# One diffusion backbone layer on 8 cores: norm rows by transposes, masks made on VectorE, and branch A as a split product

### Which function is being tuned?

```python
def mixer(h, l, p, init, fourier_fn):
    ...
    h_m, finals = mlstm_bidir(qh, kh, vh, gates, init)   # masks: s <= t forward, s >= t backward
    ...
    hn = (hf - mu) * lax.rsqrt(var + LN_EPS) * p['mh_gain'][l].reshape(N_HEADS, DV)
    og = jax.nn.sigmoid(o.reshape(B, S, N_HEADS, DV).astype(jnp.float32))
    y_a = (hn * og).reshape(B, S, DM).astype(h.dtype) @ p['w_branch_a'][l]      # (.., 2048) @ (2048, 1024)
    y_b = fourier_fn(uf) @ p['w_branch_b'][l]
    merged = jax.nn.sigmoid(ga) * y_a + jax.nn.sigmoid(gb) * y_b
    return merged @ p['w_out'][l], finals

def trunk_layer(x, mod, l, p, init, fourier_fn):
    sh1, sc1, g1, sh2, sc2, g2 = jnp.split(mod, 6, axis=-1)
    h = x * (1 + sc1) + sh1
    out, finals = mixer(h, l, p, init, fourier_fn)
    x = layer_norm(ALPHA * x + g1 * out, p['ln_gain'][l, 0], p['ln_bias'][l, 0])
    h2 = x * (1 + sc2) + sh2
    a, u = jnp.split(h2 @ p['w_ffn_in'][l], 2, axis=-1)
    f = (jax.nn.silu(a) * u) @ p['w_ffn_out'][l]
    x = layer_norm(ALPHA * x + g2 * f, p['ln_gain'][l, 1], p['ln_bias'][l, 1])
    return x, finals
```

### What was edited?

- Branch A (`wa`, 8 units, contraction 2048) becomes a split product like the output projection: its units get `w_hi` and `ring_lo`, the gated heads are split into `hm_hi` and `hm_lo`, the tokens are stationary, the result (80 x 1024) is copied by ScalarE and transposed by TensorE. The output projection's units are reordered so that a unit holds four row blocks of one column half.
- The masks and the selection matrix are no longer read from HBM with the tables: VectorE compares two small index tables (`place`, `token`). The tables shrink by 949 columns of 128 fp32 (486 KB), the smalls grow by 102 (52 KB).
- Both rows of gain and bias (`ln_row`, `ln1_row`, 80 x 2048 fp32 = 655 KB each) are no longer loaded. The first norm's output is formed on ScalarE from the transposed rows and brought back to rows by 8 transposes during the FFN; the second norm's gain and bias are made rows by 8 transposes each of a broadcast column, at FFN units 7, 11 and 15. GpSimd's two operations on `z_row` go.
- The `mod2` units move: 8 to 14 come one to three places earlier in the stream and are reduced earlier, and the last (15) comes after the first FFN unit and is reduced behind the first splits of the FFN.

```diff
-among([("wf", i) for i in range(4)], {1: 8, 3: 9})
-among([("ga", 0)] + [("wb", i) for i in range(4)], {2: 10})
-among([("ga", i) for i in range(1, 4)], {1: 11})
+among([("wf", i) for i in range(4)], {0: 8, 1: 9, 3: 10})
+among([("ga", 0)] + [("wb", i) for i in range(4)], {2: 11})
+among([("ga", i) for i in range(1, 4)], {0: 12})
 MIXED = [u for h in range(H) for u in (("wv", 2 * h), ("C", h), ("wv", 2 * h + 1))]
-among(MIXED, {1: 12})
-among([("gb", i) for i in range(4)] + [("wa", i) for i in range(KD)], {1: 13, 3: 14, 4: 15})
-STREAM += [("wk_own", 0)]
+among(MIXED, {1: 13})
+WA = DM * D // P // UW
+among([("gb", i) for i in range(4)], {0: 14})
+STREAM += [("wa", i) for i in range(WA)] + [("wk_own", 0)]
...
-SPLIT = [("wout", i) for i in range(WOUT)]
+FF = WA + WOUT
+SPLIT = [("wa", i) for i in range(WA)] + [("wout", i) for i in range(WOUT)]
 SPLIT += [("ffn_in", i) for i in range(FFN_IN)] + [("ffn_out", i) for i in range(FFN_OUT)]
-STREAM += SPLIT
+G2_AT = 6
 QUARTERED = 3
+ROWS_AT = (7, 11, 15)
+among(SPLIT[WA:], {WOUT: 15})
...
-TABLES = {"ident": P, "e_l": LT * 2 * UL, "e_c": 2 * UC, "blk": 2 * DH, "mask_l": LT * 2 * TL, "mask_c": 2 * TC,
-          "esel": ST * NSEL, "chan": 2 * 3 * P}
+TABLES = {"ident": P, "e_l": LT * 2 * UL, "e_c": 2 * UC, "blk": 2 * DH, "chan": 2 * 3 * P}
+MADE = {"mask_l": LT * 2 * TL, "mask_c": 2 * TC, "esel": ST * NSEL}
 SMALLS = {"gsel": P, "cT": KD * 2, "bmod": NMOD, "gw": KD * 16, "gbias": 1, "m0row": 1, "m0b": DH, "nT": DH * KQ,
-          "gain": H * KV, "ln": 2 * KD}
+          "gain": H * KV, "place": NSEL + ST, "ln": 4 * KD}
...
+            pe.wait_ge(made_ok, 1)
...
-            pe.wait_ge(sga_read, 2)
-            pe.wait_ge(yg_ok, H)
-            for n in range(KD):
-                w = unit("wa", n)
-                wide_group(tile_out(n // 4, n % 4),
-                           [(w[:, k * P:(k + 1) * P], wide(hm, k)) for k in range(UT_)]).then_inc(unit_done, 1)
             def split_product(out, n, r, x_hi, x_lo, first, end):
                 cols = slice(r * 512, (r + 1) * 512)
                 return in_parts(out, x_hi, x_lo, w_hi[n % NS][:, cols], ring_lo[:, UNIT[SPLIT[n]] % RING, cols], first, end)
 
 
-            for n in range(WOUT):
+            def ya_transposed(half):
+                pe.wait_ge(ya_ok, half + 1)
+                for j in range(4):
+                    k = 4 * half + j
+                    ins = nc.tensor.transpose(psum[:, 4 + half, j * T:(j + 1) * T], ya[:, k * P:(k + 1) * P],
+                                              ident[0:T, 0:T])
+                ins.then_inc(yaT_done, 1)
+
+            pe.wait_ge(sga_read, 2)
+            for n in range(WA):
+                half, h = divmod(n, H)
+                if half == 0:
+                    pe.wait_ge(hm_ok, h + 1)
                 pe.wait_ge(lo_ok, n + 1)
                 for r in range(4):
-                    half_d, k = divmod(4 * n + r, KD)
-                    pe.wait_ge(mg_ok, k // 4 + 1)
-                    ins = split_product(psum[0:T, 2 + half_d, :], n, r, mg_hi[:, k, :], mg_lo[:, k, :], k == 0, k == KD - 1)
+                    k = 4 * h + r
+                    ins = split_product(psum[0:T, half, :], n, r, hm_hi[:, k, :], hm_lo[:, k, :], k == 0, k == UT_ - 1)
                 ins.then_inc(unit_done, 1)
+                if n == H:
+                    ya_transposed(0)
+
+            for n in range(WOUT):
+                k4, half = divmod(n, 2)
+                pe.wait_ge(mg_ok, k4 + 1)
+                pe.wait_ge(lo_ok, WA + n + 1)
+                for r in range(4):
+                    k = 4 * k4 + r
+                    ins = split_product(psum[0:T, 2 + half, :], WA + n, r, mg_hi[:, k, :], mg_lo[:, k, :], k == 0, k == KD - 1)
+                ins.then_inc(unit_done, 1)
+                if n == 0:
+                    pe.wait_ge(sgb_read, 1)
+                    ya_transposed(1)
...
-            pe.wait_ge(g2_ok, 1)
-            nc.tensor.transpose(psum[0:2 * KD, 6, 0:P], g2_c[:].rearrange("p g k -> p (g k)"), ident).then_inc(g2T_done, 1)
-
             def f_transposed(c):
 
                 pe.wait_ge(ff_ok, c + 1)
+                if c < 2:
+                    pe.wait_ge(x1c_ok, c + 1)
...
+            def to_rows(i):
+                if i == 0:
+                    pe.wait_ge(g2_sb_ok, 1)
+                    pe.wait_ge(st_read, 3)
+                pe.wait_ge(rows_read, i)
+                for k in range(KD):
+                    cols = x1_c[:, k, :] if i == 0 else ln[:, 1 + i, k:k + 1].broadcast_to([P, T])
+                    ins = nc.tensor.transpose(psum[0:T, 6 + k // 4, (k % 4) * P:(k % 4 + 1) * P], cols, ident)
+                ins.then_inc(rows_out, 1)
...
+                if n == G2_AT:
+                    pe.wait_ge(g2_ok, 1)
+                    nc.tensor.transpose(psum[0:2 * KD, 6, 0:P], g2_c[:].rearrange("p g k -> p (g k)"),
+                                        ident).then_inc(g2T_done, 1)
+
+                if n in ROWS_AT:
+                    to_rows(ROWS_AT.index(n))
+
+            pe.wait_ge(rows_read, 3)
...
             act.wait_ge(unit_done, USED[MIXED[-1]])
-            for n in range(WOUT + NS - 1):
-                if n == NS - 1:
-                    act.wait_ge(unit_done, USED["wa", KD - 1])
+            split_hi(0)
+            act.wait_ge(hstat_ok, 1)
+            A(hrs[:], hmv[:, :, 1], ACT.Sqrt, bias=eps_sb[0:T, :]).then_inc(hsd_ok, 1)
+            split_hi(1)
+            split_hi(2)
+            for b in range(2):
+                merge_gate("gb", sgb, (5, 7)[b], b, sgb_read)
+            for n in range(NS, FF + NS - 1):
+                if n in (6, 10):
+                    half = (6, 10).index(n)
+                    act.wait_ge(unit_done, USED["wa", 4 * half + 3])
+                    A(ya[:, half * HALF:(half + 1) * HALF], psum[0:T, half, :], ACT.Copy).then_inc(ya_ok, 1)
                 split_hi(n)
 
             act.wait_ge(stat1_ok, 1)
             A(rs1[:], mv1[:, 1:2], ACT.Sqrt, bias=eps_sb[0:T, :]).then_inc(sd1_ok, 1)
+            for b in range(2):
+                act.wait_ge(zT_read, b + 1)
+                for k in range(4 * b, 4 * b + 4):
+                    ins = A(x1_c[:, k, :], blocks(4 + b, 4, T)[:, k % 4, :], ACT.Identity, bias=ln[:, 1, k:k + 1],
+                            scale=ln[:, 0, k:k + 1])
+                ins.then_inc(x1c_ok, 1)
...
+                if done - 1 in ROWS_AT:
+                    i = ROWS_AT.index(done - 1)
+                    act.wait_ge(rows_out, i + 1)
+                    into = z_row[:] if i == 0 else ln_row[:, i - 1, :]
+                    A(into, psum[0:T, 6:8, :].rearrange("t b n -> t (b n)"), ACT.Copy,
+                      scale=ALPHA if i == 0 else 1.0).then_inc(rows_read, 1)
...
-            pool.wait_ge(unit_done, USED["wb", 0])
-            pool.dma_start(ln_row[:], ln_rows[2:4].unsqueeze(0).broadcast_to([T, 2, D])).then_inc(ln_in, 16)
...
-            pool.wait_ge(mg_ok, 2)
-            pool.dma_start(ln1_row[:], ln_rows[0:2].unsqueeze(0).broadcast_to([T, 2, D])).then_inc(ln1_in, 16)
...
-            pool.wait_ge(zT_done, 2)
-            pool.wait_ge(ln1_in, 16)
-            nc.gpsimd.tensor_tensor(z_row[:], z_row[:], ln1_row[:, 0, :], ALU.mult).then_inc(pool_step, 1)
-            step += 1
-            pool.wait_ge(pool_step, step)
-            nc.gpsimd.tensor_tensor(z_row[:], z_row[:], ln1_row[:, 1, :], ALU.add).then_inc(x1_ok, 1)
...
+            for d, (where, mask) in enumerate(((ALU.is_lt, mask_l), (ALU.is_gt, mask_l))):
+                for s in range(LT):
+                    V.tensor_scalar(mask[:, s, d, :], place[:, own[0]], token[:, s:s + 1], -1e30, where, ALU.mult)
+                V.tensor_scalar(mask_c[:, d, :], place[:, own[1]], token[:, LT:ST], -1e30, where, ALU.mult)
+            for s in range(ST):
+                ins = V.tensor_scalar(esel[:, s, :], place, token[:, s:s + 1], None, ALU.is_equal)
+            ins.then_inc(made_ok, 1)
...
-            mod_units(8, 10)
+            mod_units(8, 11)
...
-            mod_units(10, 11)
+            mod_units(11, 12)
...
-            for h in range(H):
-                v.wait_ge(hT_done, h + 1)
-                V.tensor_tensor(hm[:, h, :, :], blocks(BANK_V[h], KV, T), og[:, KV * h:KV * (h + 1), :],
-                                ALU.mult).then_inc(yg_ok, 1)
-            v.wait_ge(g1T_done, 1)
-            V.tensor_copy(g1_sb[:], psum[0:2 * KD, 6, 0:P]).then_inc(g1_sb_ok, 1)
-            mod_units(13, 14)
-
-            v.wait_ge(sga_read, 2)
-            v.wait_ge(sgb_read, 2)
-            v.wait_ge(yb_read, 2)
-            chain(V.tensor_tensor(yb[:], yb[:], sgb[:], ALU.mult))
-            mod_units(14, 16)
...
+            def gated_head(h):
+                v.wait_ge(hT_done, h + 1)
+                b4 = slice(KV * h, KV * (h + 1))
+                chain(V.tensor_tensor(og[:, b4, :], blocks(BANK_V[h], KV, T), og[:, b4, :], ALU.mult))
+                chain(V.tensor_copy(hm_hi[:, b4, :], og[:, b4, :]))
```

(142 more changed lines are left out.)

33 lines of the change are left out of this document (10 added, 23 removed).

### What did one profiled run look like?

One profiled execution on the slowest core, in us unless ns is written; L12 is line 12 of the kernel. 1 busy time (PEld: TensorE's weight loads), 2 busy tenths in 40 slices (PEclk: granted clock), 3 DMA queues, 4 the chain that ended last, 5 costly groups with the idle time before them and its releaser, 6 DMA issues.

```text
span 407.4 us, 6037 instructions; the slowest of 8 cores (403.1 to 407.4 us)
## 1 busy us (share of the span) xinstructions
PE 382.5 (94%) x2453; PEld 303.9 (75%) x2453; DVE 287.0 (70%) x436; ACT 167.1 (41%) x249; POOL 36.4 (9%) x59
## 2 busy tenths in 40 slices
PE   5999899999999899999999999996979899999992
PEld 2873699989899889889766699995756556666661
DVE  1000505899897479879979667707988988899795
ACT  3510605400570020237256310006467657768780
POOL 1000497000000000000000001000002800000000
PEclk9999999999999899999999999999999989999997
DMA  7999999999999999999999999999999999999931
GB/s 196 324 335 331 337 333 335 328 327 336 329 337 324 339 336 325 336 316 326 310 336 342 332 336 332 330 316 338 289 301 332 327 311 327 339 335 340 308 138 32
DMA packets 20015, 127.34 MB, mean 313 GB/s; under 512 B 2370, under 2 KB 2658, under 8 KB 5620
## 3 DMA queue, kind: packets, MB, share of 16 engines
q1 hardware_dynamic: 19204, 124.12, 92.5%
q0 software_dynamic: 784, 2.84, 2.4%
HBM read 126.08 MB, written 0.87 MB: 312 GB/s over the span
## 4 chain that ended last, share of the span: by engine, by line
PE 70%; DMA 19%; DVE 4%; SPq 2%; issue 1%; ACT 1%; DVEq 0%; ACTq 0%
PE psum L472 28%; PE psum L703 10%; PE psum L705 10%; PE psum L704 10%; PE psum L436 9%; DMA ring<-in_w_q 8%; DMA ring<-in_w_ffn_in 6%; DMA ring<-in_w_wf 5%; DVE ring_lo L1351 2%; SPq L400 1%; PE psum L448 1%; ACT w_hi L979 1%; SPq L408 1%; PE psum L557 0%; PE psum L794 0%
## 5 line engine op out<-in xcount | busy, mean ns | idle before, releaser
L1351 DVE TENSOR_TENSOR ring_lo<-ring,w_hi 128x512 fp32r<-128x512 f32 (+1 forms) x70 | 89.9, 1333 | 20.9 <-ACT w_hi L979 19.8
L979 ACT ACTIVATE w_hi<-ring 128x512 fp32r<-128x512 f32 (+1 forms) x70 | 74.6, 1103 | 58.0 <-DMA ring<-in_w_wout 28.6
L472 PE MATMUL psum<-ho,ring 128*128 128x112 f32 (+1 forms) x608 | 69.0, 275 | 0.0
L472 PEld LDWEIGHTS psum<-ho,ring 128*128 128x128 f32 x608 | 68.7, 192 | 0.3
L1104 DVE SCALAR_TENSOR_TENSOR modj<-ring,crow 128x1024 f32<-128x1024 f32 x32 | 39.1, 1222 | 20.9 <-DMA ring<-in_w_mod 18.0
L1104 DVE SCALAR_TENSOR_TENSOR ring<-ring,crow 128x1024 f32<-128x1024 f32 x32 | 39.0, 1218 | 0.0
L703 PE MATMUL psum<-w_hi,h_hi 128*80 128x512 f32 x88 | 35.8, 407 | 1.2 <-DVE ring_lo L1351 1.2
L705 PE MATMUL psum<-w_hi,h_lo 128*80 128x512 f32 x88 | 35.4, 402 | 0.0
L704 PE MATMUL psum<-ring_lo,h_hi 128*80 128x512 f32 x88 | 35.1, 399 | 0.0
L1291 DVE TENSOR_TENSOR ring_lo<-ring,v_hi 128x2048 fp32r<-128x2048 f32 x12 | 27.2, 2282 | 4.0 <-ACT v_hi L955 4.0
L955 ACT ACTIVATE v_hi<-ring 128x2048 fp32r<-128x2048 f32 x12 | 22.9, 1918 | 15.6 <-PE psum L705 14.8
(11 more groups left out here) (262 smaller groups left out, 594.9 us busy)
## 6 DMA issues: line engine op xcount, KB each, us to landing
ring<-in_w_mod SPq DMA_DIRECT2D x24, 1024.0 KB, 24.9
ring<-in_w_ffn_in SPq DMA_DIRECT2D x22, 1024.0 KB, 20.8
ring<-in_w_o SPq DMA_DIRECT2D x8, 1024.0 KB, 29.0
ring<-in_w_wv SPq DMA_DIRECT2D x8, 1024.0 KB, 14.0
ring<-in_w_wa SPq DMA_DIRECT2D x8, 1024.0 KB, 17.2
ring<-in_w_ffn_out SPq DMA_DIRECT2D x8, 1024.0 KB, 21.0
ring<-in_w_q SPq DMA_DIRECT2D x4, 1024.0 KB, 32.4
ring<-in_w_wkT SPq DMA_DIRECT2D x4, 1024.0 KB, 32.0
```

What stands on the lines that cost most here:

```text
L472: ins = mm(out[:, 0:x.shape[1]], w, x, start=n == 0, stop=n == len(pairs) - 1)
L979: A(w_hi[n % NS][:, cols], ring[:, u % RING, cols], ACT.Copy).then_inc(hi_ok, 1)
L1351: V.tensor_tensor(ring_lo[:, slot, cols], ring[:, slot, cols], w_hi[n % NS][:, cols].bitcast(F32), ALU.subtract).then_inc(lo_ok, 1)
```

### What were the times without the change?

| what | value |
|---|---|
| median of 3 executions | 407.66 us |
| the profiled execution's own time | 409.39 us |
| its span on the slowest core (core 4) | 407.4 us |
| spans of the 8 cores | 403.1 to 407.4 us |
| busy PE / DVE / ACT / POOL | 382.5 / 287.0 / 167.1 / 36.4 us |
| moved by DMA | 127.34 MB, mean 313 GB/s |
| hardware queue q1 / software queue q0 | 124.12 / 2.84 MB |

### What did the forecast say?

It took the weight stream to bound the kernel up to the first layer norm, and TensorE in the FFN. Terms of -3 + 4.8 + 4 - 5 gave +0.8 us, so no change: 408 us, 401 to 415 in 8 of 10 cases.

### Faster or slower?

The kernel now needs 2.6% more time.

| what | before | after |
|---|---|---|
| median of the executions timed together | 408.77 us | 419.62 us |
| ratio, 95% interval | 1 | 1.0265 [1.0228, 1.0303] |
| profiled execution: its own time / span of the slowest core | 409.39 / 407.4 us | 419.19 / 417.4 us |
| spans of the 8 cores, and their median | 403.1 to 407.4, 405.2 us | 407.2 to 417.4, 411.4 us |
| moved by DMA | 127.34 MB | 125.58 MB |

The change made the kernel 2.65% slower.

What follows compares the result with a forecast made beforehand.

Steps and rivals of the forecast that it cites:

- -3 + 4.8 + 4 - 5 us: Whole kernel: earlier FFN start, added transposes, late modulation unit's hole, GpSimd's work ending; sum +0.8 us, called no change, chance 0.74.
- Fewer bytes bring the first layer norm 5.1 us forward, less 2 us for VectorE.: Ahead of the FFN: about 1.7 MB less at 330 GB/s gains 5.1 us, VectorE takes 2 back; FFN starts 3 earlier.
- VectorE nearly full in branch A.: Branch A: 19.4 us of remainders come, 9.8 us of dot products leave; VectorE, 2.42 us busy of 10, becomes nearly full.
- The last modulation unit opens a hole of some 4 us.: FFN's start: this unit holds VectorE for 4.9 us, which leaves TensorE a hole of some 4 us.
- 24 transposes cost 4.8 us.: FFN: 24 transposes of 128 columns at 0.2 us each add 4.8 us on a TensorE without gaps.
- Minus 5 us, since GpSimd's work ends and the old hole shrinks.: FFN: GpSimd's work beside VectorE ends and the hole around 321 us shrinks, together minus 5 us.
- strongest way to the other side: Branch A and FFN: VectorE eats the 5.1 us, the late hole stays, 416.5 us; chance given for slower 0.14.

### Why was the prediction wrong?

The forecast was no change, 408 us in a range of 401 to 415, as the sum -3 + 4.8 + 4 - 5 us; the kernel took 419.62 us, 1.0265 times as long as before.

**The main cause, outright.** The change moved VectorE from two thirds busy to full in the stage from branch A to the FFN (39.5 and 56.0 us of 60 from 240 to 300 us, core 4), and put one more piece of its work, the 4.7 us of dot products of the last modulation unit, where three split FFN units were all that TensorE had to go on. TensorE stood for 4.0 us before the fourth unit and ran behind that at its lower clock. With that one reduction left out (its columns set to zero), the FFN took 99.1 us instead of 105.3, and the kernel's ratio to before was 1.0053 [1.0014, 1.0093] where the change had 1.0265. A second, separate cause: ScalarE split the first unit of branch A ahead of the square root for the heads' norm, and so made VectorE wait 5.3 us for the root, while a weight landed and was split. With the root put first, that wait was 1.7 us, and the first layer norm's root came 50.6 us behind the normalized heads as in the changed kernel, but 56.4 us behind the products with V instead of 60.2, and the ratio was 1.0127 [1.0062, 1.0192]. The changed kernel was not timed again beside these two runs, so the lengths of the stages say more surely than the fall of the ratio what each cost is worth.

Step by step:

- *Fewer bytes bring the first layer norm 5.1 us forward, less 2 us for VectorE.* The size was about right, the FFN started 2.7 us earlier (medians 299.5 and 296.7 us), but by luck: the way was another. Bytes no longer set that time. Before, VectorE had stood idle for 11.6 us waiting for a split of the output projection's weights; after, the way from the normalized heads to the square root for that norm was a chain through VectorE of 50.6 us, the same in every run that did not change VectorE's work in it, also with the 1.3 MB of rows loaded again. It was 58.0 us before, but the heads came 5.6 us later, and that root 2.3 us earlier. At least part of the saved bytes became idle time of the DMA engines: SyncE issued nothing between 168.75 and 186.44 us, because the ring's ten slots were full until TensorE freed one; the kernel before has the same stop (170.14 to 187.92 us) but more left in its queue (four units still on their way at 186 us, against two), and the engines were at 0.67 from 190 to 200 us instead of 0.98.
- *VectorE nearly full in branch A.* Right, and it was full: busy 8.88 us of 10 from 270 to 280 us, 2.42 before. Putting the last unit's 4.7 us of dot products back there made that chain 55.2 us long.
- *The last modulation unit opens a hole of some 4 us.* Right: 3.7 to 4.0 us on every core.
- *24 transposes cost 4.8 us.* Too much: the last sixteen took 2.1 us at the full clock and started 0.11 us apart, the first eight took 1.7 us, nearly all of it at the lower. With rows loaded by DMA instead and GpSimd's work at its old place the FFN was 3.5 us shorter, 0.8 us of it idle time.
- *Minus 5 us, since GpSimd's work ends and the old hole shrinks.* **This is the step that failed.** It was larger than what there was to win: TensorE had been idle for 3.0 us of the whole FFN, and on core 4 the lower clock had cost 1.7 us more. GpSimd's two operations had held up VectorE (two remainders took 3.95 and 4.25 us there instead of 2.29), and with that TensorE's wait of 1.8 us for a product of VectorE, ahead of its transposes, did go. But it gave way to another of 1.8 us, before the first transposes to rows, which wait for VectorE's copy of the second gate. Besides the new hole of 4.0 us TensorE was idle for 2.8 us, so next to nothing came back; no run shows the 5 us, and with GpSimd's work put back at its old place, and rows loaded, the FFN was shorter and not longer.
- *What the sum left out: the clock.* On core 4 the granted clock fell at each of the two waits to the lower of its two levels (1.2 GHz of 2.4), where a 512-column matmul took 0.43 us instead of 0.23. That was 10.2 us of the FFN, 1.2 of them inside the wait itself, before 3.4 us; at half speed the difference is (10.2 - 1.2 - 3.4) / 2 = 2.8 us.

On core 4 the FFN went from 98.5 to 107.9 us: 3.8 us more idle, 2.8 us of clock, and the remaining 2.8 us are about what the transposes are worth (24 at 0.11 us would be 2.6). The sum of the prediction had +3.8 us for the FFN where the median core shows +8.1. Its strongest way to the other side, 416.5 us, came nearer: there VectorE binds through branch A and the late unit's hole is not made up for, and both happened, though the FFN still started 2.7 us earlier.

- *The slowest core.* The sum put nothing on the spread between the cores. The metric takes the slowest of eight, and it ended 6.0 us behind the median core in the profiled execution (2.2 before), 4.8 and 3.2 us in the two others behind the ratio. In the profiled one that core was already 4.8 us behind the median when its products with V began (198.0 and 193.2 us); its clock was at the lower level from 137.0 to 143.9 us, behind a wait of 2.7 us for a unit of `wf`. One core of the trace before had a dip of 3.4 us at the same place, so whether the new order of the stream makes it longer or more frequent is open.

What was tested of the rest: with both costs out, the stretch from the products with V to the last FFN matmul was 5.0 us shorter than before, about as much as the dot products that it leaves out, and there is no usable ratio for that kernel. So what masks, rows and the split product of branch A are worth by themselves was not settled. The masks were not tried alone.

### What carries over to other kernels?

When a change moves work onto an engine, add up that engine's own chain from one fixed point to the next: here VectorE's 50.6 us came back in every run that left its work alone, while bytes saved upstream ended, in part at least, as idle DMA behind a full ring. Work that has to be done somewhere costs most where the consumer lives on a few buffers alone (three split units here): what the buffers do not cover is a hole, and here the clock behind it was lost on top: the 4.7 us cost the FFN 6.2 us, and the chain to the first layer norm 4.6 us. And on an engine that runs in order, an operation whose input is ready belongs ahead of one that waits for a load.

### What did the runs show of the hardware?

VectorE additions with both inputs in SBUF stood still while GpSimd ran, in the kernel with the rows loaded again and GpSimd's work beside `h2`: 4.89 us for a pair that takes 0.56 us alone. The first of the two ended at 294.09 us, the second at 296.39, each within 0.3 us of the end of one of GpSimd's two operations (293.81 and 296.31 us). The Trainium skill, page "SBUF — State Buffer", section "SBUF: two separate sides", says that the two engines share a pair of ports under an exclusive lock and that the loser blocks, a VectorE operation with two SBUF inputs among them; the trace agrees, with the 4.89 us. The kernel before shows both sides of it (core 4): an operation with one input in PSUM took its usual 0.41 us in the middle of a GpSimd operation, while the two remainders behind it, both inputs in SBUF, took 3.95 and 4.25 us.

```profile
316.48 3.46 POOL L1068 TENSOR_TENSOR z_row<-z_row,ln_row 80x1024 f32<-80x1024 f32 x1
320.02 4.33 POOL L1071 TENSOR_TENSOR z_row<-z_row,ln_row 80x1024 f32<-80x1024 f32 x1
```

```profile
317.59 0.41 DVE L1422 TENSOR_TENSOR ft<-psum,sl 80x256 f32<-80x256 f32 x1
318.14 3.95 DVE L1351 TENSOR_TENSOR ring_lo<-ring,w_hi 128x2048 fp32r<-128x2048 f32 x1
...
322.24 4.25 DVE L1351 TENSOR_TENSOR ring_lo<-ring,w_hi 128x2048 fp32r<-128x2048 f32 x1
```

The clock also fell to its lower level right behind the 1.8 us wait before the first transposes to rows on five of eight cores (on core 4 the wait ended at 329.3 us and the level was the lower from 329.6 to 333.0 us); on the other three, with the same wait, it did not.
